# The feed-forward's first two weight tiles prepared inside the preceding output projection, with their ring at the end of the memory

## The edit

A class `Ring` now places the ring's three buffers at the end of the memory, so that they are free while the output projection runs. `down_stage` loads the first two tiles behind its own last weight tile, casts them on GpSimd behind the norm's small foldings, and splits them on VectorE in its last round: one behind the centring of token tile 0, one behind the drain of bank (1, 1). `ffn_stage` takes the ring over, and its two loads, casts and splits at the entry are gone.

```diff
+class Ring:
+    SLOTS = 2
+    def __init__(self, m, layer, norm):
+        size = self.SLOTS * KT * P * 4
+        with ExitStack() as c:
+            self.room = 3 * size
+            m.sb(f"below_ring{layer}", [P, (m.nc.sbuf_bytes_remaining - self.room) // 4], c)
+            self.raw = m.sb(f"wraw{layer}", [P, self.SLOTS, KT, P], c)
...
+    def sync(self, sp):
+        for b in range(self.SLOTS):
+            sp.dma_start(self.raw[:, b], self.sources[b]).then_inc(self.loaded[b], 16)
+    def gpsimd(self, pool, nc):
+        for b in range(self.SLOTS):
+            pool.wait_ge(self.loaded[b], 16)
+            nc.gpsimd.tensor_copy(self.wh[:, b], self.raw[:, b]).then_inc(self.w_hi, 1)
+    def low(self, dve, nc, b):
+        dve.wait_ge(self.w_hi, b + 1)
+        nc.vector.tensor_tensor(self.wlo[:, b], self.raw[:, b], self.wh[:, b].bitcast(F32), ALU.subtract) \
+            .then_inc(self.w_lo, 1)
@@ down_stage
                     sp.dma_start(raw[:, u], wd[bass.ds(i * 2 + u, 1)]
                                  .rearrange("a p k m -> (a p) k m")).then_inc(loaded[u], 16)
+            ring.sync(sp)
...
             norm.gpsimd(pool)
+            ring.gpsimd(pool, nc)
@@ Norm.early_vector
         drained(0, 1)
         self.centre(dve, 0, done)
+        if self.ring:
+            self.ring.low(dve, self.m.nc, 0)
         drained(1, 1)
+        if self.ring:
+            self.ring.low(dve, self.m.nc, 1)
         drained(0, 2)
@@ Norm.vector
         low(0, 1)
-        between(0)
-        between(1)
+        if between:
+            between(0)
+            between(1)
         self.centre(dve, 2)
@@ ffn_stage
-            norm.sync(sp)
...
-            norm.high(pool)
             norm.rounded(pool)
...
-            norm.vector(dve, lambda b: split_lo("up", 1, b, b))
+            norm.vector(dve)
```

More of the change, by code:

```diff
@@ L167, in toeplitz @@
     return out
+class Ring:
[6 more added lines that the diff above has]
+            self.raw = m.sb(f"wraw{layer}", [P, self.SLOTS, KT, P], c)
+            self.wh = m.sb(f"wh{layer}", [P, self.SLOTS, KT, P], c, F32R)
+            self.wlo = m.sb(f"wlo{layer}", [P, self.SLOTS, KT, P], c, F32R)
+        self.sources = [m.d["wfi"][layer, 0, :, b] for b in range(self.SLOTS)]
+        for n in ("w_in0", "w_in1", "w_hi", "w_lo"):
+            norm.S[n] = m.sem(f"ring{layer}_{n}")
+        self.loaded = [norm.S["w_in0"], norm.S["w_in1"]]
+        self.w_hi, self.w_lo = norm.S["w_hi"], norm.S["w_lo"]
+    def sync(self, sp):
[9 more added lines that the diff above has]
+            .then_inc(self.w_lo, 1)
 def down_stage(m, tag, wd, rhs, layer, part, ctx, norm, restore=False):
@@ L192, in down_stage @@
     norm.begin(rhs)
+    ring = norm.ring
     with nc.Block() as block:
@@ L340, in __init__ @@
     def __init__(self, m, layer, part, final=False):
-        self.m, self.final = m, final
+        self.m, self.final, self.ring = m, final, None
         tag = f"{layer}{part}"
@@ L356, in begin, with place @@
         self.room = room
-    def place(self, rs, split=None, ahead=()):
-        self.rs, self.hT, self.split, self.ahead = rs, self.m.hT, split, ahead
+    def place(self, rs, split=None):
+        self.rs, self.hT, self.split = rs, self.m.hT, split
     def squares(self, t):
@@ L494, in gpsimd @@
             pool.wait_ge(S["folded"], self.folds)
[L496 to L501, removed]
     def rounded(self, pool):
@@ L510, in sync @@
         m, S, cols = self.m, self.S, self.cols
-        for tile, source, loaded, _, _ in self.ahead:
-            sp.dma_start(tile, source).then_inc(loaded, 16)
         if self.final:
@@ L724, in ffn_stage @@
     sl = m.sb(f"sl{layer}", [P, 7, N], ctx, F32R)
-    raw, wh, wlo, loaded, w_hi = ring
+    raw, wh, wlo, loaded = ring.raw, ring.wh, ring.wlo, ring.loaded
     u_ = m.sb(f"u{layer}", [P, 2, UW], ctx)
@@ L729, in ffn_stage @@
     tally = y[:, 0, 0:N]
-    names = ("w_lo", "u_ready", "u_moved", "down_ready", "added", "staged", "tap0", "tap2", "silu",
+    names = ("u_ready", "u_moved", "down_ready", "added", "staged", "tap0", "tap2", "silu",
              "convolved", "gated", "kept", "zeroed", "scaled", "turns", "chain", "tallied", "mean")
     S = {n: m.sem(f"ffn{layer}_{n}") for n in names}
-    S["w_hi"] = w_hi
+    S["w_hi"], S["w_lo"] = ring.w_hi, ring.w_lo
     ENTRY = [b * NTOK + t for t in range(NTOK) for b in range(2)]
@@ L2231, in even_mixer @@
             sample_stage(m, "mlas", c, m.hT, 0, q, kpe[R, TP:NKEYS], lat[:, TP:NKEYS], up=up, loaded=[(up_loaded, 16)])
+    following.ring = Ring(m, 0, following)
     with ExitStack() as c:
         down_stage(m, "e", d["woe"], m.hT, 0, 0, c, following)
+        assert m.nc.sbuf_bytes_remaining >= following.ring.room
 def mla_up(m, q, kT, v, wq, wkv, cq, lat, kpe, rope, rot, R):
@@ L2417, in odd_mixer @@
                              loaded=[(cl, 16 * (4 + parts)), (spread_mask, 16 * parts)])
+        following.ring = Ring(m, 1, following)
         down_stage(m, "o", d["woo"], qd, 1, 0, outer, following, restore=True)
+        assert m.nc.sbuf_bytes_remaining >= following.ring.room
 VALUES = 15
@@ L2986, in ffn_with_norms @@
         hl = m.sb(f"hl{layer}", [P, KT, N], c, F32R)
-        raw = m.sb(f"wraw{layer}", [P, 2, KT, P], c)
-        wh = m.sb(f"wh{layer}", [P, 2, KT, P], c, F32R)
-        wlo = m.sb(f"wlo{layer}", [P, 2, KT, P], c, F32R)
         m.recycle(norm, following)
-        loaded, w_hi = [m.sem(f"w{layer}_loaded{b}") for b in range(2)], m.sem(f"w{layer}_hi")
         with ExitStack() as scratch:
@@ L2995, in ffn_with_norms @@
             rs = m.sb(f"rs{layer}0", [P, N], scratch)
-        norm.place(rs, split=(hh, hl), ahead=[(raw[:, b], m.d["wfi"][layer, 0, :, b], loaded[b], wh[:, b], w_hi)
-                                              for b in range(2)])
-        ffn_stage(m, layer, hh, hl, (raw, wh, wlo, loaded, w_hi), c, norm, following)
+        norm.place(rs, split=(hh, hl))
+        ffn_stage(m, layer, hh, hl, norm.ring, c, norm, following)
+        assert m.nc.sbuf_bytes_remaining >= norm.ring.room
 def build_program(nc, dram):
```

## The program it belongs to

```
x = layer_norm(DN_ALPHA * x + g_m * out, W['ln_mix_g'][l], W['ln_mix_b'][l])   # out = mixer @ w_out
h = x * (1 + sc_f) + sh_f
out, cs = conv_ffn(h, prev, W['ffn_w_in'][l], W['ffn_conv_w'][l], ...)
...
def conv_ffn(h, prev, w_in, conv_w, conv_b, w_out):
    u = h @ w_in                       # then a causal convolution of width 3, silu(gate) * a
    ...
    return (jax.nn.silu(g) * a) @ w_out, ...
```

## Baseline

| | |
|---|---|
| median of 3 runs | 2987.62 us (2984.81 to 2989.12) |
| profiled execution, its own time | 2983.47 us |
| its span in the trace | 2981.7 us |
| TensorE matmul (PE) | 2811.2 us busy, 94% |
| VectorE (DVE) | 1503.7 us busy, 50% |
| ScalarE (ACT) | 897.2 us busy, 30% |
| GpSimd (POOL) | 440.1 us busy, 15% |
| granted TensorE clock, 732 to 740, 740 to 748, 748 to 756, 756 to 768 us | 0.86, 0.50, 0.79, 1.00 |
| layer 0: first feed-forward step on VectorE, first product of the entry | 736.62 us, 746.70 us |
| layer 1: the same | 2164.62 us, 2174.70 us |
| layer 1: the second scale-and-shift, the two weight splits, TensorE's wait for the first | 3.01, 2.36 and 5.73 us |

### Profiler output for the unedited kernel

The page is one execution under the profiler, slowest core; times in us unless marked ns, Lnnn a source line. Parts: engine busy times, 40 slices in busy tenths (PEclk is TensorE's granted clock), DMA queues, the critical chain, the costliest instruction groups (busy, mean ns, idle before and its releaser), DMA issues. The chain is left out here.

```text
span 2981.7 us, 45894 instructions
## 1 busy us (share of the span) xinstructions
PE 2811.2 (94%) x17561; PEld 2525.6 (85%) x17561; DVE 1503.7 (50%) x2636; ACT 897.2 (30%) x1796; POOL 440.1 (15%) x688
## 2 busy tenths in 40 slices
PE   7989999988999999999989999998989999999996
PEld 3556667768999999999979688676979999999995
DVE  1023476545644443453572888654565435445356
ACT  1112444221421120211231678764052112012122
POOL 0000000001111111111110144661011111111110
PEclk8988989979999999999988999999999999999998
DMA  8450000010111111111112156002011111111111
GB/s 333 145 168 1 22 8 1 1 43 29 50 40 45 50 44 48 50 36 57 35 59 76 36 177 188 14 8 93 23 57 42 43 50 46 46 50 34 58 34 70
DMA packets 53508, 179.59 MB, mean 60 GB/s; under 512 B 7272, under 2 KB 16040, under 8 KB 48328
## 3 DMA queue, kind: packets, MB, share of 16 engines
q1 hardware_dynamic: 51008, 173.85, 17.7%
q10 hardware_dynamic: 2344, 3.61, 0.6%
HBM read 163.31 MB, written 13.51 MB: 59 GB/s over the span
## 5 line engine op out<-in xcount | busy, mean ns | idle before, releaser
L836 PE MATMUL ps<-t_hh,t_wh 128*128 128x352 f32 x2112 | 683.9, 324 | 18.2 <-DVE t_wlo L961 11.5
L836 PE MATMUL ps<-t_hl,t_wh 128*128 128x352 f32 x2112 | 678.6, 321 | 0.0
L836 PE MATMUL ps<-t_hh,t_wlo 128*128 128x352 f32 x2112 | 678.3, 321 | 0.0
L961 DVE TENSOR_TENSOR t_wlo<-t_wraw,t_wh 128x1024 fp32r<-128x1024 f32 (+2 forms) x152 | 164.8, 1085 | 734.5 <-POOL t_wh L811 734.5
L836 PEld LDWEIGHTS ps<-t_hh,t_wh 128*128 128x128 f32 x2112 | 397.6, 188 | 22.9 <-DVE t_wlo L961 13.5
L836 PEld LDWEIGHTS ps<-t_hl,t_wh 128*128 128x128 f32 x2112 | 398.2, 189 | 0.0
L836 PEld LDWEIGHTS ps<-t_hh,t_wlo 128*128 128x128 f32 x2112 | 397.3, 188 | 0.0
L935 ACT ACTIVATE t_u<-ps 128x320 f32<-128x320 f32 (+1 forms) x352 | 123.1, 390 | 909.1 <-PE ps L836 851.2
L836 PE MATMUL ps<-t_sh,t_wh 128*128 128x352 f32 x1056 | 342.2, 324 | 2.2 <-DVE t_xT L1034 1.7
L836 PE MATMUL ps<-t_sl,t_wh 128*128 128x352 f32 x1056 | 340.8, 323 | 0.0
L836 PE MATMUL ps<-t_sh,t_wlo 128*128 128x352 f32 x1056 | 340.8, 323 | 0.0
(11 more groups left out here) (383 smaller groups left out, 4594.4 us busy)
## 6 DMA issues: line engine op xcount, KB each, us to landing
t_wraw<-in_wfi SPq DMA_DIRECT2D x88, 512.0 KB, 3.8
t_wada<-in_wada SPq DMA_DIRECT2D x32, 1024.0 KB, 6.6
t_bdsa<-in_wada SPq DMA_DIRECT2D x32, 512.0 KB, 5.8
t_wraw<-in_wfo SPq DMA_DIRECT2D x32, 384.0 KB, 3.1
t_wraw<-in_wfo SPq DMA_DIRECT2D x32, 320.0 KB, 2.9
t_bdsa<-in_wo SPq DMA_DIRECT2D x15, 512.0 KB, 7.9
t_xT<-in_xT SPq DMA_DIRECT2D x1, 4224.0 KB, 20.1
x_scratch<-t_xT SPq DMA_DIRECT2D x1, 4224.0 KB, 14.0
```

Of the source, the lines that this page charges most:

```text
L836: mm = nc.tensor.matmul(ps[:, bank, 0:NT], w[:, b, k], x[:, slots[k], cols], start=k == n == 0, stop=k == total - 1 and n == 2)
L961: nc.vector.tensor_tensor(wlo[:, b, 0:k], raw[:, b, 0:k], wh[:, b, 0:k].bitcast(F32), ALU.subtract) \
```

## Measured

New time over old: 1.0067, so slower.

The changed kernel took 3004.36 us (median of 5 runs, 3001.66 to 3010.9) against 2986.39 us for the kernel before: ratio 1.0067, 95% interval 1.0054 to 1.0079. Between the medians it is slower by 18 us. Its profiled execution took 3006.76 us, with a span of 3004.9 us.

What follows compares the result with a forecast made beforehand. VectorE's chain, not TensorE, was taken to bound the feed-forward's entry. 2.35 + 1.43 = 3.8 us per layer, 7.6 us for two, at no cost in the tail, gave 2980 us, range 2976.5 to 2984.5.

Steps and rivals of the forecast that it cites:

- After this entry TensorE is full again: After the feed-forward's entry in each layer: TensorE has no more gaps, so all that VectorE's chain gains stays to the end.
- The entry's gain: Output projection's hand-over to the feed-forward: weight splits removed, 2.35 us, plus 1.43 us from moved casts; 3.8 us per layer.
- The hidden part of the gain: VectorE's second scale-and-shift at the entry: without GpSimd's casts beside it, 1.58 us instead of 3.01 us, 1.43 us gained.
- a risk: TensorE idles about 2 us before the second token tile; a clock fall delays the third's inverse root 1 to 1.5 us.
- The projection's tail: End of the output projection: added casts and splits fit into GpSimd's idle time and VectorE's 2.67 us wait; cost nothing.
- The way to a slower kernel: Tail splits delay the last drains by 2.4 us per layer, entry bound by activations at low clock: about 2992 us.

## Looking back

### Why the prediction was wrong

**The cause.** The change also moved the weight ring to another address, and that made every product of the feed-forward slower. Its end-of-memory placement starts the ring at byte 188256 (counted from the first buffer), so that the start of the weights minus that of the activations, modulo 128 bytes, is 32, where it had been 0. TensorE's 9,504 feed-forward products then follow each other every 0.162 us instead of every 0.159 (up) and 0.161 us (down): 6,336 x 3.0 ns + 3,168 x 1.3 ns = 23 us. With the ring lowered by 32 bytes and all else of the change kept, the kernel took 2981.66 us instead of 3004.36 us, 0.17% less than before the change (interval 0.06 to 0.28%) and inside the forecast range of 2976.5 to 2984.5 us. With the old kernel's ring raised by 32 bytes, and nothing loaded early, it took 3006.14 us. The clock is no rival: it is granted at 1.00 from 800 to 1480 us, in the loop of layer 0, before and after the change.

**The step that failed.** "After this entry TensorE is full again, so what VectorE's chain gains is kept to the end" takes the rate of the products for granted. The prediction priced everything that the change does to the order of work and nothing that it does to addresses, though the new placement stood in the diff. That term was missing: +23 us against a forecast gain of 7.6 us. A slower kernel had a chance of 0.04 in the prediction, and by another cause (the tail, below).

**The entry's gain: right in kind, half the size.** Removing the two splits (2.35 us) and the casts beside VectorE's second scale-and-shift was forecast to shorten VectorE's chain by 3.8 us per layer. Measured from its first step to its last, it became shorter by 2.6 us in layer 0 and by 1.5 us in layer 1: 4.1 us, not 7.6 us. Whole kernels with the early work and the old distance agree: 2981.66 us (the ring moved) and 2982.72 us (the activations moved) against 2986.02 us for the kernel before in the same session, though the second is not clear of noise (ratio 0.9982 to 1.0005).

- The hidden part of the gain was there: with no cast beside it, the second scale-and-shift took 1.58 us instead of 3.01 us. The Trainium skill, page "SBUF — State Buffer", section "Who interferes with whom", says that VectorE's `tensor_scalar` in its two-port mode and a GpSimd instruction exclude each other; the trace agrees: of the four steps, the two that lay beside the casts took 1.18 and 1.17 us instead of 0.46 us, and each ended 0.2 us behind the end of a cast.
- What took part of it back was named in the prediction as a risk and left out of its sum. TensorE, done early with the first token tile, stood idle for 2.0 us (layer 0) and 2.7 us (layer 1). Its granted clock was 1.00 in the 8 us before the layer 0 products resumed and averaged 0.71 in the 4 us around them. The hand-out of the third tile's norm came late, and VectorE waited 1.29 and 2.12 us for it (the prediction had said 1 to 1.5 us in each layer): 3.8 - 1.3 = 2.5 and 3.8 - 2.1 = 1.7 us, close to what was measured. That it was the clock shows in one entry in which it did not fall: in layer 1 of the changed kernel with its ring moved to lie 64 bytes off the activations, TensorE stood idle for 2.78 us too, the clock stayed at 1.00, VectorE did not wait, and its chain became shorter by 3.7 us, what the sum had said. In the other nine entries of the five traces with the early work the clock fell. Why it held in this one stays open.

**The projection's tail: right.** The prediction put the cost of the casts and splits there at nothing. Both splits fitted into VectorE's gap, and 0.70 us of waiting was left behind them. In layer 0, from the drains behind that wait to the first feed-forward step it was 11.99 us against 11.82 us. The way to a slower kernel that the prediction named, splits delaying the last drains, did not happen.

**What stays open.** Why the difference of the addresses matters to TensorE is not shown by these runs; they show that it does, and for which values. The Trainium skill, page "TensorE: Matmul & The Clock Gate", section "Step-by-step: what each phase is for", says that the streamed operand and the weight load have read ports of their own, so that loading the next tile's weights takes nothing from the running product. By that alone the place of one operand against the other should not matter. In these runs it is worth up to 3.0 ns a product, so here the measurement decides; whether it is the reads that meet, no run shows. Only fp32r operands of 352 columns and multiples of 32 bytes were tried.

### What to carry to other kernels

When a change moves a buffer that TensorE reads, compare the distance between products in an untouched loop before crediting or blaming the new order of work: 1.3 to 3.0 ns a product over 9,504 products outweighed the whole gain. A buffer placed "at the end of what is left" gets whatever alignment the remainder has; rounding its start down until it had the activations' offset against 128 bytes cost 32 bytes and brought 22.7 us. And where TensorE gets work earlier but must then wait, price the lower clock behind that wait: it took 3.4 of the forecast 7.6 us here.

### What the runs showed of the hardware

The distance between TensorE's products (128 x 128 weights, 352 columns, fp32r) follows the signed difference of the start bytes, weights minus activations, modulo 128: 0.1590 us in the up- and 0.1610 us in the down-projection at 0, 0.1621 and 0.1622 us at +32, 0.160 us in both at 64 and at -32. Neither the weights' own alignment nor the height in memory changes it: with both operands 32 bytes off the 64-byte grid, and the weights at the end of the memory, it is 0.1590 us in the up-projection. It showed no tie to what the other engines did (0.161 to 0.163 us in every 2 us from 890 to 940 us, after the change), and the granted clock in the loop was the same (1.00 before and after).

After idle times of TensorE of 2.0 to 2.8 us in the entry, the granted clock fell from 1.00 in nine of ten cases, as low as 0.50 (1.2 GHz); in one, after 2.78 us, it stayed at 1.00.
